# Dilated attention with both heads of a pair at once on halves of TensorE's rows

### What is the reference?

```python
DILATED_PATTERNS = ((128, 1), (512, 4), (2048, 16))
...
def _dilated_mixture_attention(q, k, v):
    for window, dil in DILATED_PATTERNS:
        half = window // (2 * dil)
        ...
        o, lse = _banded_window_attention(to_res(q), to_res(k), to_res(v), half)
        ...
    w = jax.nn.softmax(jnp.stack(lses), axis=0)
    out = jnp.einsum("pbsh,pbshd->bshd", w, jnp.stack(outs).astype(jnp.float32))
```

### What does the change do?

The dilated attention goes by pairs of heads. A group has two banks, one for each head of the pair. Queries lie in one tile for a pair (`qa`), and each head's scores are a matmul of 64 rows, head 0 on rows 0 to 63 of the array and head 1 on rows 64 to 127. Mask and value matmuls are also of 64 rows, one for each half of the block's keys, and leave out queries that this half can't reach; each value matmul runs in one of two phases, so that the two heads use opposite halves. The near blocks are no longer split at the four accumulation banks' queries. Far and mid sums of a quarter are copied from PSUM to SBUF, and near sums are added to them there. The denominators of the first three pairs are inverted by way of three DMAs (gather into a tile of 16 columns, store to HBM, spread to 64 rows), as mixer 0 does, and the products are taken by POOL for even heads and by DVE for odd ones; the last pair's are inverted on ScalarE. Buffers for the merge's weights are laid out anew and loaded at other places, and one semaphore counts the stores of all the bias tables in place of three.

```diff
+def reach(lo, hi, half, zone):
+    return (lo, min(hi, 2 * zone)) if half == 0 else (max(lo, 0), hi)
+def a_far(b):
+    ps = range(4 * b, 4 * b + 4)
+    units = [(0, p, (p * 128, ((1, 128),)), 128 * (p % 4), 128) for p in ps]
+    masks = [[(512 + 64, ((0, 4), (1, 64)), 64, ((128, 4), (1, 64)))], [(512, ((0, 4), (1, 64)), 0, ((128, 4), (1, 64)))]]
+    values = [[(0, p, (128 * (p % 4), ((1, 128),)), b, (128 * (p % 4), ((1, 128),))) for p in ps] for half in range(2)]
+    return Group(units, masks, values)
+def a_mid(b, ks):
+    units, masks, values, col = [], [[], []], [[], []], 0
+    for k in ks:
+        lo, hi = (-16 if k else 0), (48 if k < 3 else 32)
+        n = hi - lo
+        units.append((2, b * 4 + k, (b * 512 + 32 * k + lo, ((128, 4), (1, n))), col, 4 * n))
+        for half in range(2):
+            zones = [z for z in ((-16, 16), (0, 32))[half] if lo <= z < hi]
+            masks[half].append((256 + zones[0] + 16, ((64, 4), (32, len(zones)), (1, 16)), col + zones[0] - lo, ((n, 4), (32, len(zones)), (1, 16))))
+            u0, u1 = reach(lo, hi, half, 16)
+            values[half].append((2, b * 4 + k, (col + u0 - lo, ((n, 4), (1, u1 - u0))), b, (32 * k + u0, ((128, 4), (1, u1 - u0)))))
+        col += 4 * n
+    return Group(units, masks, values)
+def a_near(ms):
+    units, masks, values, col = [], [[], []], [[], []], 0
+    for m in ms:
+        lo, hi = (-4 if m else 0), (12 if m < 15 else 8)
+        n = hi - lo
+        units.append((1, m, (8 * m + lo, ((128, 16), (1, n))), col, 16 * n))
+        for half in range(2):
+            u0, u1 = reach(lo, hi, half, 4)
+            masks[half].append((u0 + 4, ((16, 16), (1, u1 - u0)), col + u0 - lo, ((n, 16), (1, u1 - u0))))
+            cuts = sorted({u0, u1} | {32 * t - 8 * m for t in range(1, 4) if u0 < 32 * t - 8 * m < u1})
+            for w0, w1 in zip(cuts, cuts[1:]):
+                t = (8 * m + w0) // 32
+                values[half].append((1, m, (col + w0 - lo, ((n, 16), (1, w1 - w0))), 4 + t, (8 * m + w0 - 32 * t, ((32, 16), (1, w1 - w0)))))
+        col += 16 * n
+    return Group(units, masks, values)
...
+        groups += [a_far(b), a_mid(b, (0, 1)), a_mid(b, (2, 3))]
+    return groups + [a_near((m, m + 1)) for m in range(0, 16, 2)]
...
+    qa = [at("q_a%d" % hp, 81920 + 4096 * hp, [128, S], BF16) for hp in range(4)]
...
-    num, den = sums[0:2], rdenb
+    suma = sums[0:2] + [at("sums_a%d" % i, off, [128, S], F32) for i, off in ((2, 65536), (3, 73728))]
...
+    def pe_scores_a(pe, s, n):
+        hp, i = n // NA, n % NA
+        for e in range(2):
+            b, g = F["sca", s, n, e]
+            if g:
+                pe.wait_ge(s_free[b], g)
+        if i in (FIRST_MID, FIRST_NEAR):
+            pe.wait_ge(s_kc[i == FIRST_NEAR], s * 4 + hp + 1)
+        b = F["sca", s, n, 0][0]
+        for order, block, queries, col, nq in A_GROUPS[i].units:
+            keys = (kt[hp], k1, k4[hp % 2])[order]
+            for e in range(2):
+                pe.matmul(bank(b + e, col, nq), lhsT=keys[64 * e:64 * e + 64, block * 128:(block + 1) * 128], rhs=tap(qa[hp], S, *queries, 64 * e, 64),
+                          start=col == 0, stop=False, skip_group_check=True)
+    def pe_masks_a(pe, s, n):
+        b = F["sca", s, n, 0][0]
+        for half, masks in enumerate(A_GROUPS[n % NA].masks):
+            for m0, mdims, c0, cdims in masks:
+                last = [pe.matmul(bankap(b + e, c0, cdims), lhsT=(identb if e == half else identx)[64 * e:64 * e + 64, :],
+                                  rhs=tap(band, 1280, 640 * half + m0, mdims, 64 * e, 64), start=False, stop=True, skip_group_check=True)
+                        for e in range(2)]
+        for mm in last:
+            mm.then_inc(s_full[b + 1], 1)
+    def pe_values_a(pe, s, n, phase, touched):
+        hp, i = n // NA, n % NA
+        group = A_GROUPS[i]
+        if phase:
+            pe.wait_ge(s_pva0, 2 * (s * 4 * NA + n + 1))
+        else:
+            pe.wait_ge(*freed(("sca", s, n, 0)))
+            order, block = group.units[0][:2]
+            if i == FIRST_NEAR:
+                pe.wait_ge(s_va[hp % 2], 16 * (s * 2 + hp // 2 + 1))
+            elif order == 2 and block % 4 == 0:
+                pe.wait_ge(s_vm[hp % 2][block // 4], 16 * (s * 2 + hp // 2 + 1))
+        ex = expb[exp_index(s, 1, n) % NEXP]
+        last = {}
+        for pair in itertools.zip_longest(*group.values):
+            for half, value in enumerate(pair):
+                if value is None:
+                    continue
+                order, block, (e0, edims), step, (o0, odims) = value
+                e = half ^ phase ^ n % 2
+                b, g = F["acca", s, hp, step, e]
+                first = (hp, step, e) not in touched
+                if first:
+                    touched.add((hp, step, e))
+                    if g:
+                        pe.wait_ge(s_free[b], g)
+                v = (v16, v1[hp % 2], v4[hp % 2])[order]
+                row, v0 = (3072, block * 192) if order else (12288, block * 768 + hp * 192)
+                last[half] = pe.matmul(bankap(b, o0, odims), lhsT=tap(v, row, v0 + e * 64, [(1, 128)], 64 * half, 64),
+                                       rhs=tap(ex, 1024, e * 512 + e0, edims, 64 * half, 64), start=first, stop=True, skip_group_check=True)
+        for mm in last.values():
+            mm.then_inc(s_pva if phase else s_pva0, 1)
...
-                    pe_mod_place(pe, s, ("head", mixer, j // NG[mixer]))
+        for n in range(4 * NA + LOOK_A + 1):
+            j = n - LOOK_A
+            if n < 4 * NA:
+                pe_scores_a(pe, s, n)
+            if j >= 1:
+                pe_values_a(pe, s, j - 1, 1, touched)
+            if n < 4 * NA:
+                pe_masks_a(pe, s, n)
+            if 0 <= j < 4 * NA:
+                pe_values_a(pe, s, j, 0, touched)
+            if j >= 1 and j % (NA // 2) == 0:
+                pe_mod_place(pe, s, ("half", 1, j // (NA // 2) - 1))
...
+                if mixer:
+                    act.activation(out=qa[hp][:, tcn * 512:tcn * 512 + 512], in_=bank(b), func=AF.Identity).then_inc(s_free[b], 1)
+                else:
...
-                        i = act.activation(out=qt[hp][e][64 * e:64 * e + 64, tcn * 512:tcn * 512 + 512], in_=bank(b, 0, 512, 64 * e, 64), func=AF.Identity)
-                i.then_inc(s_free[b], 1)
+                    i.then_inc(s_free[b], 1)
...
+    def act_exp_a(act, s, n):
+        b = F["sca", s, n, 0][0]
+        act.wait_ge(s_full[b + 1], F["told", ("sca", s, n, 1)] + 2)
+        if n >= NEXP:
+            act.wait_ge(*values_a_done(s, n - NEXP + 1))
+        else:
+            act.wait_ge(s_pv, group_index(s, 8 * NG))
+        cols = A_COLS[n % NA]
+        act.activation(out=tap(expb[exp_index(s, 1, n) % NEXP], 1024, 0, [(512, 2), (1, cols)]), in_=bankap(b, 0, [(512, 2), (1, cols)]), func=AF.Exp, scale=0.125).then_inc(s_free[b], 1)
+    def act_rden_last(act, s):
+        wait_att_a(act, s, 2)
+        for x in range(2):
+            part = (64 * x, [(128, 16), (1, 64)])
             for e in range(2):
-                for b in (2 * k, 2 * k + 1):
-                    act.wait_ge(*freed(("acc", s, 1, 2 * hp + e, b)))
-            act.activation(out=half, in_=half, func=AF.Ln).then_inc(s_ln, 1)
-        else:
-            act.wait_ge(s_ln, 2 * (s * 4 + hp) + k - 1)
-            act.activation(out=half, in_=half, func=AF.Exp, scale=-1.0).then_inc(s_rdena, 1)
...
-    def dve_copy_a(dve, s, h, b):
-        hp, e = h // 2, h % 2
-        dve.wait_ge(s_pv, group_index(s, 1, h * NG[1] + DONE[1][b]))
-        if b == 0:
-            if hp:
-                dve.wait_ge(*att_written(s, 1, 2 * hp - 2))
-            else:
-                dve.wait_ge(*att_written(s, 0, 7))
-        for t, p0 in ((den, 64 - 64 * e), (num[hp % 2], 64 * e)):
-            i = dve.tensor_copy(out=t[64 * e:64 * e + 64, b * 512:(b + 1) * 512], in_=bank(b, 0, 512, p0, 64))
-        i.then_inc(s_free[b], 1)
-    def dve_att_a(dve, s, hp):
-        dve.wait_ge(s_rdena, 2 * (s * 4 + hp + 1))
-        dve.tensor_tensor(out=att[1][:, hp * S:(hp + 1) * S], in0=num[hp % 2][:], in1=den[:], op=ALU.mult).then_inc(s_atta, 1)
+    def dve_sum_a(dve, s, hp, step, e):
+        b, _ = F["acca", s, hp, step, e]
+        t = suma[(2 * hp + e) % 4]
+        dve.wait_ge(*values_a_done(s, hp * NA + A_DONE[step]))
+        if step == 0 and hp == 0:
+            dve.wait_ge(*att_written(s, 7))
+        if step == 0 and hp >= 2:
+            dve.wait_ge(s_atta[e], s * 4 + hp - 1)
+        if step < 4:
+            dve.tensor_copy(out=t[:, step * 512:(step + 1) * 512], in_=bank(b)).then_inc(s_free[b], 1)
+            return
+        if step == 4:
+            for done in (2, 3):
+                dve.wait_ge(*freed(("acca", s, hp, done, e)))
+        rows = tap(t, S, 32 * (step - 4), [(128, 16), (1, 32)])
+        dve.tensor_tensor(out=rows, in0=bankap(b, 0, [(32, 16), (1, 32)]), in1=rows, op=ALU.add).then_inc(s_free[b], 1)
```

(140 more changed lines are left out.)

279 lines of the change are left out of this document (145 added, 134 removed).

### Where does the old version spend its time?

One profiled execution on the slowest core, in us unless ns is written; L12 is line 12 of the kernel. 1 busy time (PEld: TensorE's weight loads), 2 busy tenths in 40 slices (PEclk: granted clock), 3 DMA queues, 4 the chain that ended last, 5 costly groups with the idle time before them and its releaser, 6 DMA issues.

```text
span 3400.9 us, 52691 instructions; the slowest of 8 cores (3357.4 to 3400.9 us)
## 1 busy us (share of the span) xinstructions
PE 3116.9 (92%) x18692; PEld 1612.6 (47%) x18692; DVE 1800.2 (53%) x2422; ACT 1441.5 (42%) x1939; POOL 752.6 (22%) x470
## 2 busy tenths in 40 slices
PE   2879899979999989999997999995999999799999
PEld 1344584434444435577443444442547644344444
DVE  2422345657776543335566777552333456677732
ACT  2343473335443215456334444321546633454421
POOL 2413210013332011321002433101132101233310
PEclk9989899989999989999998999997999999899999
DMA  7784645332424773336243341677334724233142
GB/s 163 153 174 109 142 98 143 73 108 38 87 41 106 195 195 99 84 102 147 85 107 80 50 74 32 165 192 150 85 84 103 174 59 109 62 62 63 32 118 106
DMA packets 234637, 361.13 MB, mean 106 GB/s; under 512 B 163968, under 2 KB 176784, under 8 KB 227344
## 3 DMA queue, kind: packets, MB, share of 16 engines
q1 hardware_dynamic: 213072, 240.59, 25.5%
q0 software_dynamic: 20736, 116.04, 19.9%
q10 hardware_dynamic: 576, 1.12, 0.1%
HBM read 373.71 MB, written 76.75 MB: 132 GB/s over the span
## 4 chain that ended last, share of the span: by engine, by line
PE 71%; DMA 12%; DVE 6%; ACT 5%; issue 4%; POOL 2%; SPq 1%; DVEq 0%; ACTq 0%; POOLq 0%
PE ps L724 27%; PE ps L572 10%; PE ps L698 8%; DMA x_next<-x 4%; PE ps L676 4%; PE ps L691 4%; PE ps L599 4%; PE ps L747 4%; PE ps L629 3%; PE ps L601 3%; PE ps L560 3%; ACT squares L793 1%; DMA y<-x 1%; DVE h_rows L1025 1%; DVE x_next L1021 1%
## 5 line engine op out<-in xcount | busy, mean ns | idle before, releaser
L724 PE MATMUL ps<-hT,w_up 128*128 128x512 bf16 x4224 | 918.4, 381 | 5.5 <-ACTq L444 5.5
L724 PEld LDWEIGHTS ps<-hT,w_up 128*128 128x128 bf16 x4224 | 414.6, 98 | 508.7 <-issue 14.6
L1207 DVE SCALAR_TENSOR_TENSOR t_val<-ps,spt,t_val 128x384 f32<-128x384 f32 (+3 forms) x528 | 359.7, 744 | 199.1 <-ACT t_val L928 191.9
L838 ACT ACTIVATE exp<-ps 128x1024 bf16<-128x1024 f32 (+7 forms) x432 | 381.2, 889 | 179.8 <-PE ps L601 165.6
L1260 POOL TENSOR_TENSOR gT<-t_gate,t_val 128x1024 bf16<-128x1024 f32 x132 | 308.6, 2353 | 423.5 <-DVE t_gate L1207 401.4
L747 PE MATMUL ps<-w_down,gT 128*128 128x512 bf16 x1824 | 394.3, 379 | 3.3 <-DMA w_down<-w_down 2.4
L1207 DVE SCALAR_TENSOR_TENSOR t_gate<-ps,spt,t_gate 128x384 f32<-128x384 f32 (+3 forms) x528 | 359.6, 744 | 30.8 <-ACT t_gate L928 23.2
L698 PE MATMUL ps<-hT,w_gate 128*128 128x512 bf16 x1536 | 346.7, 379 | 0.0
L572 PE MATMUL ps<-hT,w_qk 128*128 128x512 bf16 x1536 | 332.5, 379 | 0.0
L747 PEld LDWEIGHTS ps<-w_down,gT 128*128 128x128 bf16 x1824 | 178.2, 98 | 219.5 <-issue 5.2
L928 ACT ACTIVATE t_gate<-ps,spt 128x1024 f32<-128x1024 f32 x132 | 158.5, 1204 | 229.9 <-POOL gT L1260 174.3
(11 more groups left out here) (185 smaller groups left out, 3651.2 us busy)
## 6 DMA issues: line engine op xcount, KB each, us to landing
w_up<-w_up POOLq DMA_DIRECT2D x66, 512.0 KB, 6.2
x_merge<-x SPq DMA_DIRECT2D x48, 512.0 KB, 5.4
x<-x_merge SPq DMA_DIRECT2D x48, 512.0 KB, 2.7
x<-x SPq DMA_DIRECT2D x48, 512.0 KB, 3.5
y<-x SPq DMA_DIRECT2D x48, 512.0 KB, 4.5
x_next<-x SPq DMA_DIRECT2D x32, 512.0 KB, 4.3
rden<-rden_rows SPq DMA_DIRECT2D x24, 512.0 KB, 6.3
w_gate<-w_gate POOLq DMA_DIRECT2D x24, 512.0 KB, 9.2
```

The costliest lines, as they stand in the source:

```text
L724: i = pe.matmul(bank(4 * half + tcn), lhsT=wup[u % 3][:, half * 1024 + k * 128:half * 1024 + k * 128 + 128], rhs=hT[:, k * S + tcn * 512:k ...
L838: act.activation(out=tap(expb[p % NEXP], 1024, 0, [(512, 2), (1, cols)]), in_=bankap(b, 0, [(512, 2), (1, cols)]), func=AF.Exp, scale=0.12 ...
L1207: return dve.scalar_tensor_tensor(out=t[:, lo:hi], in0=bank(b, src, hi - lo), scalar=w, in1=t[:, lo:hi], op0=ALU.mult, op1=ALU.add)
```

### How fast was the old version?

| | before |
|---|---|
| median of 3 runs, us | 3382.44 (3376.8 to 3842.19) |
| span of the profiled execution, slowest core, us | 3400.9 (cores from 3357.4) |
| PE busy, us | 3116.9 (92%) |
| DVE busy, us | 1800.2 (53%) |
| ACT busy, us | 1441.5 (42%) |
| POOL busy, us | 752.6 (22%) |
| mean granted TensorE clock, die medians | 0.979 and 0.978 |
| chain that ended last | PE 71%, DMA 12%, DVE 6%, ACT 5%, issue 4%, POOL 2% |

### Faster or slower?

The edit cost 1.6% of the run time.

| | before | after |
|---|---|---|
| median of 5 runs, us | 3382.44 (3376.8 to 3842.19) | 3442.98 (3435.66 to 3907.28) |
| span of the profiled execution, slowest core, us | 3400.9 | 3446.4 (cores from 3417.0); its own time 3447.9 |
| PE, ACT busy, us | 3116.9, 1441.5 | 3052.9, 1388.9 |
| mean granted clock, die medians | 0.979, 0.978 | 0.963, 0.966 |

The changed kernel is slower: the ratio to the kernel before is 1.0163, 95% interval 1.0124 to 1.0203, with 3382.44 us some 55 us. The ratios here leave out the executions in which one die ran at a lower clock; the highest values of a range are such ones. TensorE and ScalarE are both busy for less time than before, and the kernel takes longer all the same.

The account below looks back on a forecast made before the run. The prediction took TensorE to bound the kernel nearly throughout, with ScalarE setting the dilated attention's pace after the change. Terms of -80, +54, +10 and -9 gave -25 to -30 us: 3353 us, between 3300 and 3415.

Parts of the forecast that it names:

- the gain set against it: Dilated attention: TensorE falls to 62 us a sequence, ScalarE sets the pace at some 85 us, giving back about 80 us.
- The stall of VectorE at the product: Dilated attention: VectorE waits for the odd head's spread, stalling TensorE 4 to 10 us for each of three pairs, 54 us.
- 4.3 us for a store and 6.3 for a spread: Denominators' DMA route: a store and a spread twice in a row, queued behind value loads of about 7 to 10 us.
- two small terms of +10 and -9 us: First sequence's table 6 load waiting for table 5's store, some 10 us lost; later near values, 9 us gained.
- The bias tables' one semaphore: First sequence: table 6's load waits for table 5's store (8.7 us) behind its load (17.8 us), some 10 us lost.
- Later near values: Start of each dilated stage: near values are needed later, gaining about 3 us a stage, 9 us in the sum.
- The other side: Dilated attention: half-row matmuls don't overlap or weight loads stand open, TensorE stays the limit, about 3460 us; over 2% slower: 0.08.

### Why was the prediction wrong?

The forecast was 3353 us, a gain of 25 to 30 us; measured were 3443 us, a loss of 55 to 60. The main cause of the loss is the DMA route of the denominators (gather, store to HBM, spread) in VectorE's program order. Without the first three pairs' denominators the kernel takes 0.9958 of the time before, with them 1.0163: the route costs about 69 us of 3382. The stretch from the projections of the dilated branch to the merge, called the stage here, says the same more sharply, over three sequences and as medians of the cores: 603 us before, 659 in the changed kernel, 585 without the route. The route's 69 us had been put at 54; the term that failed is the gain set against it, forecast at 80 us and measured at some 14.

- **The stall of VectorE at the product was forecast, and too small.** The prediction had it at 54 us: the odd head's product comes after the first near sums of the next pair, waits there for the spread, and TensorE then stops for want of a bank. The trace shows this chain, with VectorE waiting 11.78 us and TensorE 12.65 us in the third pair of the last sequence. Measured were 69 us by the ratios, whose intervals would still allow 54, and 74 us by the stages. VectorE's own waits were close to what was said, 18 to 25 us a sequence where 18 had been put down; the stages lost 25. A small part of the difference is the clock: with the same matmuls, TensorE's busy time on core 5 was 3 to 5 us longer in each stage than without the route, at a granted clock of 0.85 to 0.89 where 0.94 to 1.00 stood.
- **A store is not sized by its median.** The prediction took 4.3 us for a store and 6.3 for a spread. In the third pair the first store's spread could go out only 17.5 us behind it. With the two stores and spreads issued ahead of the value loads that distance fell to 9.65 us, and in the second pair, where it was 6.7, to 1.46 (both in the last sequence), and 29 us of the kernel's time came back (1.0163 to 1.0076). The 9.65 us that stayed come right behind 2 MB of weights that GpSimd loads; that these are the reason was not tried. The Trainium skill's page "DMA: Bandwidth & Descriptors", section "Queues, rings and completion order", says that each DMA engine takes a queue's descriptors in the order of its ring. By that rule a small store is not begun before what its own queue holds ahead of it, and the reordered stores agree: 6.7 us became 1.46.
- **Much of the cost is the place of the wait.** With the stores first and VectorE's product moved from behind the first near sums to behind the last ones, the same DMAs ran, VectorE waited under 4 us a sequence, and the kernel took 1.0008 (0.9985 to 1.0031) of the time before, another 23 us less. The two moves together give back some 52 of the 69 us; the rest is not taken apart. With ScalarE inverting as exp(-ln) in place of the route the kernel took 1.0052 (0.9976 to 1.0128).
- **The step that failed is the gain.** The prediction said that TensorE's work for the four pairs of a sequence falls to 62 us, that ScalarE then sets the pace at 78 us of exps, 85 us with fill and end, and that this gives back 80 us over three stages. Half-row matmuls of the two heads do run side by side, 0.00 to 0.02 us apart. But the kernel without the route, in which this gain would stand nearly alone (two small terms of +10 and -9 us cancel), gained 14 us (ratio 0.991 to 1.0007), 18 by the stages. On core 5, from the first mask matmul of a sequence to its last, it took 108.3, 101.8 and 97.0 us, where the kernel before took 114.9, 107.0 and 107.7. TensorE was busy in these for 87.2, 81.4 and 79.3 us, not 62. The 62 were scaled by columns from 96 us, which was the busy time in a window of 100 us and not that of all four pairs (101 to 106 us), and the rest of the difference says that busy time did not fall in proportion to the columns. In a pair of heads of 24.4 us TensorE was busy for 20.0 and ScalarE for 19.1: neither sets the pace alone. A floor from one engine's busy time was taken for the time itself.
- **Where a pair's 5.3 us over ScalarE's 19.1 are.** Some 2.5 us are two waits at the near blocks, where TensorE needs a bank whose sums VectorE adds to SBUF, 1.3 us for the two heads' banks. The accumulation that the kernel before did in PSUM, with one copy at a head's end, has become a round trip in the middle of a pair. With adds of a sixteenth of the size a pair took 1.3 us less and the kernel 14 us less (0.9918). The other gaps, 0.2 to 0.35 us in front of single exps, could be closed (masks ahead of the second phase of values, a fourth exp buffer), but the near waits grew by as much and the kernel got no faster (0.9986). How the rest divides between the banks' turnaround, TensorE's own 20.0 us and the order of work at a pair's end stays open. The page "TensorEngine Tiling (Array Packing)" of the Trainium skill, section "PSUM Bottleneck", warns of this side: tiling speeds up TensorE, and not the emptying of PSUM. The trace agrees: without the route TensorE still stood for 3.7 us in two pairs (49 us) in front of near values, waiting for VectorE's sums.
- **The bias tables' one semaphore cost less than said, as far as one can tell.** The load of table 6 did wait for table 5's store, 17.7 us, as forecast. The second projections of the first sequence began at 288.0 us in the median of the cores, against 284.3 before, and at 286.3 to 291.2 in the six kernels with an edit, which have the same code up to there: 2 to 7 us, where 10 had been put down.
- **Later near values** were to give 9 us over three sequences. No run isolates this; the 14 us hold it.
- **The other side was named for another reason.** The text gave a slower kernel, at 3460 us, to half-row matmuls that don't overlap or weight loads in the open. They do overlap. That 3460 lies near the measured 3443 is luck.

### What carries over to other kernels?

Ask of every wait that a change puts into an engine's program what stands behind it. Here VectorE took its work in the order of its program: a product that nobody needed soon waited 11.78 us ahead of sums that freed TensorE's banks, and moving it behind three more steps of sums (six adds) was worth 23 us. A small transfer on a critical route must be sized with what is in flight ahead of it, not with its median. And when a limit is cut, the next engine's busy time is only a bound: look for the handshakes that were hidden (a bank's turnaround, a buffer's reuse), and for what the first engine still has to do, before the difference is booked as a gain.

### What did the runs show of the hardware?

Matmuls of 64 rows on the two halves of the array ran side by side, writing to two PSUM banks in turn: eight of 64x128 took 0.40 us from the first start to the last end, where a single one takes 0.22 and one of 128x512, with half of the eight's columns, 0.38. This is the kernel without denominators:

```profile
2580.42 0.40 PE L712 MATMUL ps<-q_a,k 64*128 64x128 bf16 x8
2580.71 0.40 PE L755 MATMUL ps<-exp,v_far 64*128 64x128 bf16 x8
2580.93 0.27 PE L720 MATMUL ps<-band,identb 64*128 64x256 bf16 x1
2580.95 0.36 PE L720 MATMUL ps<-band,ident_crossed 64*128 64x256 bf16 x2
```

The granted clock followed the stalls. In the changed kernel's third pair of the last sequence it was 1.00 from 2670 to 2680 us (TensorE busy for 7.40 us), 0.80 from 2680 to 2690 (3.18 us, the wait of 12.65 us begins at 2684), 0.52, near the lower level of 1.2 GHz, from 2690 to 2700 (3.23 us), and 1.00, the level of 2.4 GHz, again from 2700 on. Over 100 us of the stage it was 0.90 in the changed kernel, 1.00 in the kernel without the denominators, and 0.98 before.
